# Half-width products in the recurrence, and another order of work in the last four turns

## The chip, the cores and the metric

The kernel runs on the 8 cores of one Trainium2 chip. Each core has TensorE (matrix products; PE and, for its weight loads, PEld in the rows), VectorE (DVE), ScalarE (ACT), GpSimd (POOL) and the DMA queue's engine SyncE (SP). Time is microseconds (us) on the device, of the slowest core. The cores don't exchange data: each computes the whole recurrence up to its own tokens.

## The reference

One step of a hybrid decoder layer for a prompt of 2048 tokens and 8 samples of 8 tokens. The part that the change touches is the delta-rule recurrence of 12 heads of size 64, and what is done to its output:

```python
def step(s, inp):
    r_t, w_t, k_t, v_t, kk_t, a_t = inp
    sa = jnp.einsum('bhvk,bhk->bhv', s, -kk_t)
    s = (s * w_t[:, :, None, :] + sa[..., None] * (kk_t * a_t)[:, :, None, :]
         + v_t[..., None] * k_t[:, :, None, :])
    return s, jnp.einsum('bhvk,bhk->bhv', s, r_t)
...
o = ((o - mean) * lax.rsqrt(var + GN_EPS)).reshape(b, t, D_RWKV) * ln_x_w + ln_x_b
bonus = jnp.sum(rh * kh * r_k, axis=-1, keepdims=True) * vh
o_rwkv = ((o + bonus.reshape(b, t, D_RWKV)) * g).astype(x.dtype)
```

`g` is a gate made of the input, and beside it a pooling mixer makes `o_pool`. Then come the branch products, `w_out` and the feed-forward part.

## The kernel before

It has three phases. Phase a projects the input (0 to about 430 us of the profiled execution), phase b does the recurrence (to about 1334 us), phase c the branches and the feed-forward part. Only phase b changes.

Phase b takes the tokens in chunks of 128: 16 chunks of the prompt (t = 0 to 15), of which the last two are the core's own and give outputs, then the 8 tokens of its sample (t = 16). `turns(body)` runs a body for t = 0 to 17 on every engine. A turn t does two things: the preparation of chunk t (products of keys among themselves, `ah` by its semaphore, lines L1173 and L1181; masking them on VectorE, L946 to L958; the inverse of a triangular matrix in levels, L1314, L1326 and L1332, with L981 on VectorE and L812 and L816 on ScalarE), and the finishing of chunk q = t - 1 with the state of the recurrence. Turns 0 to 13 are called early here; turns 14, 15 and 16 prepare chunks with outputs (`full(t)`), and turns 15, 16 and 17 finish such chunks (`outputs`). Turn 17 prepares nothing (n = 0).

Finishing chunk q is this chain:

- `inner` (L1347, L1348): the state's part, one product of 128 columns for each pair of heads with the block-diagonal state `sc`, and the part of `vt`, 12 products of 64 columns. In two parts, around the transposes of `vt` and `ket` (L1122).
- ScalarE copies it to `xu[:, 0]` (`take`, L879); `solve` (L1359) multiplies with the inverse `tt`; ScalarE copies the result to `xu[:, 1]`.
- `attend` (L1367 to L1369), for outputs alone: the state's part, the part of `xu` and the part of `vt` for each head, all after `us` (the copy to `xu[:, 1]`).
- `states` (L1381, L1383): 24 products of 64 by 64 columns; VectorE adds them to the state in `take_state` (L1052, two instructions of 64 partitions), GpSimd multiplies by the decay (`carry_state`, L716, semaphore `sn`), VectorE scales the state for the next chunk in `scale_state` (L1042, two instructions).
- For outputs: mean (`norm_mean`, L1066 to L1072, semaphore `oc`), variance (L884 on ScalarE, L1078), the power on GpSimd (L684, L686, semaphore `rs`), then L1082, L696 and L699 (`onb`), the gate (`gate`, L1396, and L1087), transposes and the mixer's product (`mixed`, L1122 and L1404), and the copies to `kept.o` (`finish`).

All engines run their instructions in the order in which they are written; semaphores alone join them. All four accumulators `pA` to `pD` are two banks of 512 columns; `inner`, `solve`, `attend`, `states` and `gate` all use `pD`, one after the other. `keep_clock` (L1117) issues products of zeros.

TensorE's records show each matmul of type f32 twice: one instruction is two pieces, so `solve`'s 12 instructions are 24 pieces.

## Time and profile before

| what | value |
|---|---|
| median of 3 runs | 1617.59 us (1617.58 to 1622.81) |
| the profiled execution's own time | 1620.12 us |
| its span, slowest core (core 1) | 1618.3 us (the 8 cores: 1605.7 to 1618.3) |
| PE busy | 1376.0 us, 85% |
| DVE busy | 1026.9 us, 63% |
| ACT busy | 673.0 us, 42% |
| POOL busy | 409.6 us, 25% |

Busy times are averages over stages with different limits. In a timeline row, the number in brackets is the idle time of the engine just before it, with what ended it; "issue" means that the profile shows no releaser. The granted clock of TensorE is 1.00 at 2.4 GHz and 0.50 at 1.2 GHz.

### The profile page before, as it was taken

The numbers are of one execution on the slowest core, as the hardware profiler recorded it, in microseconds if no ns is written. First come the engines' busy times: TensorE is split into PE (matmuls) and PEld (weight loads), VectorE is DVE, ScalarE is ACT, GpSimd is POOL, SyncE is SP. The second block draws the span as 40 slices with busy tenths as digits, with TensorE's granted clock in tenths as the row PEclk, the third lists the DMA queues.
The fourth block names the chain that finished last, engine by engine and source line by source line (L and its number), as shares of the span: only waits on it lengthen the run. The fifth ranks groups of instructions, "written<-read, shape, count | busy, mean of one in ns | idle before, by whom it ended". The sixth has DMA issues, their size and how long they took to land. (4 is left out here: it accounts for less than half of the span.)

```text
span 1618.3 us, 31966 instructions; the slowest of 8 cores (1605.7 to 1618.3 us)
## 1 busy us (share of the span) xinstructions
PE 1376.0 (85%) x13067; PEld 1250.6 (77%) x13067; DVE 1026.9 (63%) x2020; ACT 673.0 (42%) x1268; POOL 409.6 (25%) x314
## 2 busy tenths in 40 slices
PE   5989999999568888888888888888868668899996
PEld 5979999999557767777777677776756538799996
DVE  5655555696347777777777777777745317576752
ACT  4210101123136666556556665564615104444541
POOL 2100000266032233334332333343352230200001
PEclk9989999999869999999999999999987658799998
DMA  5521222165310000000000000011000037356650
GB/s 171 184 78 38 91 70 70 51 190 162 94 51 23 23 4 20 22 23 22 23 22 23 2 22 23 22 34 37 6 3 3 6 98 211 104 183 178 204 179 28
DMA packets 81583, 113.27 MB, mean 70 GB/s; under 512 B 13536, under 2 KB 65120, under 8 KB 81440
## 3 DMA queue, kind: packets, MB, share of 16 engines
q1 hardware_dynamic: 81440, 111.23, 22.9%
q8 instruction: 106, 1.74, 0.4%
q14 instruction: 37, 0.30, 0.1%
HBM read 92.60 MB, written 18.61 MB: 69 GB/s over the span
## 5 line engine op out<-in xcount | busy, mean ns | idle before, releaser
L63 PE MATMUL a_pp<-a_xh,a_wh 128*128 128x384 f32 (+2 forms) x824 | 264.0, 320 | 16.2 <-DVE a_wl L182 12.0
L64 PE MATMUL a_pp<-a_xl,a_wh 128*128 128x384 f32 (+2 forms) x824 | 262.4, 318 | 0.0
L65 PE MATMUL a_pp<-a_xh,a_wl 128*128 128x384 f32 (+2 forms) x824 | 262.1, 318 | 0.0
L981 DVE TENSOR_TENSOR b_x<-b_pB,b_lvl 128x512 f16<-128x512 f32 (+1 forms) x246 | 157.4, 673 | 66.4 <-PE b_pB L1314 64.9
L63 PEld LDWEIGHTS a_pp<-a_xh,a_wh 128*128 128x128 f32 x824 | 159.6, 194 | 17.4 <-issue 12.0
L64 PEld LDWEIGHTS a_pp<-a_xl,a_wh 128*128 128x128 f32 x824 | 159.4, 193 | 0.0
L65 PEld LDWEIGHTS a_pp<-a_xh,a_wl 128*128 128x128 f32 x824 | 159.3, 193 | 0.0
L1314 PE MATMUL b_pB<-b_t,b_ph 128*128 128x128 f16 (+1 forms) x984 | 92.4, 219 | 47.0 <-DVE b_x L981 25.3
L1559 DVE TENSOR_TENSOR c_wl<-k_masked,c_wh 128x1024 fp32r<-128x1024 f32 (+1 forms) x76 | 99.2, 1308 | 43.5 <-ACT c_wh L1516 41.6
L1516 ACT ACTIVATE c_wh<-k_masked 128x1024 fp32r<-128x1024 f32 (+1 forms) x76 | 85.5, 1127 | 83.7 <-PE c_pb L65 32.5
L1314 PEld LDWEIGHTS b_pB<-b_t,b_ph 128*128 128x128 f16 (+1 forms) x984 | 59.3, 97 | 75.8 <-DVE b_x L981 39.0
L812 ACT ACTIVATE b_t<-b_pA 128x512 f16<-128x512 f32 (+1 forms) x147 | 81.0, 551 | 68.5 <-PE b_pA L1326 65.1
L812 ACT ACTIVATE b_t<-b_pC 128x512 f16<-128x512 f32 (+1 forms) x147 | 85.4, 581 | 50.7 <-PE b_pC L1326 50.5
L364 DVE SCALAR_TENSOR_TENSOR a_out<-a_dif,a_mu,a_raw 128x384 f32<-128x384 f32 (+2 forms) x85 | 75.2, 885 | 31.4 <-DMA s_fm<-a_out 23.2
L741 POOL TENSOR_TENSOR b_rn<-b_rn,b_mhalf 128x12 f32<-128x12 f32 (+1 forms) x17 | 38.5, 2267 | 191.6 <-DVE b_rn L1020 191.6
L182 POOL TENSOR_TENSOR a_wl<-a_wraw,a_wh 128x1024 fp32r<-128x1024 f32 x29 | 72.7, 2525 | 49.9 <-ACT a_wh L178 49.8
L63 PE MATMUL c_pa<-k_o,c_wh 128*128 128x264 f32 x224 | 67.4, 301 | 11.1 <-DVE c_wl L1559 4.2
L249 POOL TENSOR_TENSOR a_rstd<-a_rstd,a_mhalf 128x3 f32<-128x3 f32 x6 | 6.0, 993 | 269.7 <-DVE a_rstd L321 269.7
L710 POOL TENSOR_TENSOR b_tt<-b_ph,b_w 128x512 f16<-128x512 f16 (+1 forms) x34 | 37.3, 1099 | 125.4 <-DVE b_ph L958 125.4
L178 ACT ACTIVATE a_wh<-a_wraw 128x1024 fp32r<-128x1024 f32 x38 | 39.4, 1056 | 70.3 <-DMA a_wraw<-in_w_in 64.9
L1496 POOL TENSOR_TENSOR c_rstd<-c_rstd,c_mhalf 128x3 f32<-128x3 f32 x3 | 2.6, 856 | 257.2 <-DVE c_rstd L1576 257.2
L345 DVE TENSOR_TENSOR a_raw<-a_pp,a_row 128x384 f32<-128x384 f32 (+1 forms) x65 | 34.3, 527 | 52.3 <-PE a_pp L65 52.2
(266 smaller groups left out, 3866.5 us busy)
## 6 DMA issues: line engine op xcount, KB each, us to landing
k_masked<-in_w_ffn_in SPq DMA_DIRECT2D x44, 512.0 KB, 3.8
a_wraw<-in_w_in SPq DMA_DIRECT2D x38, 512.0 KB, 4.8
b_fm<-s_fm SPq DMA_DIRECT2D x14, 832.0 KB, 4.9
k_masked<-in_w_ffn_out SPq DMA_DIRECT2D x16, 704.0 KB, 4.4
s_fm<-a_out SPq DMA_DIRECT2D x52, 192.0 KB, 2.0
a_xraw<-in_xT SPq DMA_DIRECT2D x16, 384.0 KB, 7.3
s_fm<-a_out SPq DMA_DIRECT2D x33, 128.0 KB, 1.8
k_masked<-in_w_branch SPq DMA_DIRECT2D x8, 512.0 KB, 6.1
```

Of the source, the lines that this page charges most:

```text
L63: pe.matmul(out, lhs[0], rhs[0], start=first, stop=False)
L64: pe.matmul(out, lhs[0], rhs[1], start=False, stop=False)
L65: return pe.matmul(out, lhs[1], rhs[0], start=False, stop=last)
L178: act.activation(slot(i)[0], wraw[:, i % NWRAW], ACT.Copy).then_inc(wh_done, 1)
L182: eng.tensor_tensor(slot(i)[1], wraw[:, i % NWRAW], slot(i)[0].bitcast(F32), ALU.subtract).then_inc(sem, 1)
L364: dve.scalar_tensor_tensor(out[:, b, 0:w], dif[:, 0:w], mu[:, s:s + 1], raw[:, b, 1:1 + w], ALU.mult, ALU.add).then_inc(mixed_done, 1)
L741: pool.tensor_tensor(rn[0:n, 1], rn[0:n, 0], mhalf[0:n], ALU.pow).then_inc(S["rn"], 1)
L812: act.activation(dst, src, ACT.Copy).then_inc(S["tc"], 1)
L981: dve.tensor_tensor(x16[0:n, hs, 0:n], bank(pB, g % 2, n), lb, ALU.mult).then_inc(S["xm"], 1)
L1314: mm = pe.matmul(o[0:n, 0:n], ph[0:n, k, 0:n], t16[0:n, k, 0:n], start=True, stop=True)
L1516: act.activation(wh[:, i % NSPLIT, 0:width(i)], raw_slot(i)[:, 0:width(i)], ACT.Copy).then_inc(wh_done, 1)
L1559: dve.tensor_tensor(wl[:, i % NSPLIT, 0:width(i)], raw_slot(i)[:, 0:width(i)], wh[:, i % NSPLIT, 0:width(i)].bitcast(F32), ALU.subtract).t ...
```

## The change

It has three parts.

**Half-width products.** `inner` and `solve` of chunks of 128 tokens, and the parts of `attend`, no longer write all 128 output partitions with one instruction of 64 columns; `half_columns` writes the upper and the lower 64 with one each. The state's part becomes `from_state`: for each head one product with its own 64 rows of `ar` and of the state, where there was one for each pair with a block-diagonal matrix. So `sc` halves, and even heads lie in the first bank of `pD`, odd ones in the second.

```diff
+            def from_state(p, u2, w, n):
+                for h in range(H):
+                    pe.matmul(pdh(p, h, n), ar[q_(h), u2, h // 2, w, 0:n], sc[q_(h), h // 2], start=h < 2, stop=False)
+            def half_columns(o, lhs, rhs, n, start, stop):
+                for c in (top, low) if n == P else (slice(0, n),):
+                    mm = pe.matmul(o[c], lhs[:, c], rhs, start=start, stop=stop)
+                return mm
...
-                    mm = pe.matmul(pdh(pD, k, n), tt[0:n, u2, k, 0:n], xu[0:n, 0, hc(k)], start=True, stop=True)
+                    mm = half_columns(pdh(pD, k, P), tt[0:n, u2, k], xu[0:n, 0, hc(k)], n, True, True)
```

**The state in one instruction.** `states` writes one bank of `pD`, and `take_state` and `scale_state` are one instruction of 128 partitions each.

```diff
-                for r in (top, low):
-                    added = pD[r, :, 0:384].rearrange("p c (b w) -> p c b w", b=3)[:, :, :, r]
...
+                added = pD[:, 0, 0:384].rearrange("p (b d) -> p b d", b=RB)
+                dve.tensor_tensor(st[:, z], sc[:], added, ALU.add).then_inc(S["dsa"], 1)
```

**The turns 15 to 17.** What `attend` can do without `xu` is done ahead of it (`attend_known`), into `pC` or `pA`; the bonus product moves ahead of it; `states` goes between the key products; GpSimd's `first_level` no longer stands behind the normalisation; the gate waits for `dsa` and not for `sn`; and for the sample, `from_state`, `inner` and `attend_known` move from turn 17 into turn 16. In turn 17 the gate and the mixer's products have other banks, `oc` is multiplied by `lnw` early (`weighted`), and the last addition is on VectorE.

```diff
+                        if outputs and h0 in (4, 6):
+                            pe.wait_ge(S["bets"], done(t))
+                            if h0 == 4:
+                                bonus(t, n)
+                            attend_known(pC, u2, range(3 * h0 - 12, 3 * h0 - 6), n2)
+                        if outputs and h0 == 8:
                             pe.wait_ge(S["us"], done(q))
-                            attend(u2, range(2 * h0 - 8, 2 * h0 - 4), n2)
+                            attend(pC, u2, n2)
+                        if outputs and h0 == 10:
+                            states(q, u2, n2)
...
                 else:
                     solve(q, u2, n2)
+                    keep_clock(pB, 3)
                     pe.wait_ge(S["us"], done(q))
-                    attend(u2, range(H), n2)
-                if two and not n:
+                    attend(pA, u2, n2)
+                    keep_clock(pB, 3)
+                    gate(q, u2, n2, pB)
                     states(q, u2, n2)
+                    keep_clock(pC, 8)
+                    mixed_windows(q, u2, n2, pC)
...
+                    else:
+                        pe.wait_ge(S["s0c"], done(t))
+                        pe.wait_ge(S["ol"], done(fx(q)))
+                        pe.wait_ge(S["pll"], done(fx(q)))
+                        from_state(pD, u, 0, n)
+                        inner(u, range(H), n)
+                        attend_known(pA, u, range(H), n)
...
-            def gate(q, u2, n2):
-                pe.wait_ge(S["sn"], done(q))
```

The order on TensorE in an early turn, from `inner` to the first rows behind `solve`. Before:

```order
L1347 MATMUL b_pD<-b_sc,b_ar 128x128
L1348 MATMUL b_pD<-b_vt,k_masked 128x64 x2
...
L1122 MATMUL b_pC<-b_ident,b_fm 128x128 x6
L1122 MATMUL b_pB<-b_ident,b_ke 128x128 x6
...
L1122 MATMUL b_pC<-b_ident,k_work 128x128 x6
L1181 MATMUL b_pA<-b_ar,k_work 128x128 x4
...
L1359 MATMUL b_pD<-b_xu,b_tt 128x64 x12
```

The first two rows stand three times ahead of the transposes of `vt` (`b_fm`) and `ket` (`b_ke`) and three times behind them. Now:

```order
L1377 MATMUL b_pD<-b_sc,b_ar 128x64 x12
L1382 MATMUL b_pD<-b_vt,k_masked 64x64 x12
L1131 MATMUL b_pC<-b_ident,b_fm 128x128 x6
L1131 MATMUL b_pB<-b_ident,b_ke 128x128 x6
L1382 MATMUL b_pD<-b_vt,k_masked 64x64 x12
L1131 MATMUL b_pC<-b_ident,k_work 128x128 x6
L1197 MATMUL b_pA<-b_ar,k_work 128x128 x4
...
L1382 MATMUL b_pD<-b_xu,b_tt 64x64 x24
```

All of the state's part now stands ahead of the transposes, and only half-width products behind them.

The order on TensorE in turn 15, from behind `solve` to the last key products (L1189 now). Now:

```order
L1189 MATMUL b_pB<-b_ar,b_ke 128x256 x2
L1292 MATMUL b_pC<-b_rk,b_sq 128x2 x6
L1377 MATMUL b_pC<-b_sc,b_ar 128x64 x12
L1382 MATMUL b_pC<-b_vt,k_masked 64x64 x12
L1189 MATMUL b_pA<-b_ar,k_work 128x256 x2
...
L1382 MATMUL b_pC<-b_xu,k_masked 64x64 x24
...
L1421 MATMUL b_pD<-b_xu,b_bet 64x64 x2
L1423 MATMUL b_pD<-b_vt,b_ket 64x64 x2
...
L1225 MATMUL b_pB<-b_ident,b_tt 128x128 x8
```

The bonus product (L1292, was L1188) and `states` (L1421, L1423) stood behind the last key product and, `states`, behind the transposes of `tt`; both are now among the key products.

The order on GpSimd in turn 15, from the bonus's factor `b_sq` on. Before:

```order
L679 TENSOR_TENSOR b_xu<-b_vt,b_bon 128x768
L682 TENSOR_TENSOR b_xu<-b_xu,b_lnb 128x768
L684 TENSOR_TENSOR b_mv<-b_mv,b_gneps 128x12
L686 TENSOR_TENSOR b_mv<-b_mv,b_mhalf 128x12
L710 TENSOR_TENSOR b_tt<-b_ph,b_w 128x512 x2
L746 TENSOR_TENSOR b_pl<-k_work,b_ph 128x512 x3
```

Now:

```order
L677 TENSOR_TENSOR b_sq<-b_fm,k_work 128x768
L718 TENSOR_TENSOR b_tt<-b_ph,b_w 128x512
L683 TENSOR_TENSOR b_xu<-b_vt,b_bon 128x768
L686 TENSOR_TENSOR b_xu<-b_xu,b_lnb 128x768
L718 TENSOR_TENSOR b_tt<-b_ph,b_w 128x512
L694 TENSOR_TENSOR b_mv<-b_mv,b_gneps 128x12
L696 TENSOR_TENSOR b_mv<-b_mv,b_mhalf 128x12
```

The two `first_level` products (`b_tt<-b_ph,b_w`) stand ahead of the variance's two rows.

## Rows read from the trace of the kernel before

**Rows 1.** Busy times by stretch: start:end, length, each engine's busy us (instructions), PEclk, DMA.

```profile
600.00:700.00 100.00, 85.16 (x1045) 72.68 (x1046) 75.27 (x134) 59.09 (x122) 36.90 (x24) 1.00 0.08 22
1200.00:1300.00 100.00, 72.80 (x782) 57.36 (x782) 40.75 (x121) 29.99 (x80) 32.34 (x50) 0.72 0.03 9
```

**Rows 2.** Timeline, start of an early turn: `ke` on GpSimd, `al` on VectorE.

```profile
740.50 2.34 POOL L736 TENSOR_TENSOR b_ke<-k_work,b_em 128x768 f32<-128x768 f32 x1 [0.65 <-ACT b_em L873]
743.58 0.94 DVE L934 TENSOR_TENSOR b_ar<-k_work,b_ep 128x768 f32<-128x768 f32 x1
```

**Rows 3.** Timeline, VectorE's waits and TensorE's behind them, one early turn.

```profile
701.53 0.45 DVE L951 COPY_PREDICATED k_work<-b_mask,b_pA 128x256 f32<-128x256 uint32 x1 [3.05 <-issue]
706.42 0.06 DVE L943 MEMSET b_pace<- 128x1 f32 x1 [0.51 <-PE b_pA L1181]
710.17 0.40 PE L1206 MATMUL b_pC<-b_ident,b_tt 128*128 128x128 f16 x4 [1.02 <-DVE b_tt L962]
713.51 1.11 DVE L1052 TENSOR_TENSOR b_st<-b_sc,b_pD 64x384 f32<-64x384 f32 x2
714.65 1.89 DVE L981 TENSOR_TENSOR b_x<-b_pB,b_lvl 128x512 f16<-128x512 f32 x3
```

**Rows 4.** Busy times by stretch: `inner`'s two parts, `solve`, `states`.

```profile
740.28:742.25 1.97, 1.94 (x18) 1.97 (x19) 1.82 (x2) 0.08 (x1) 1.75 (x1) 1.00 0.00 0
743.56:745.75 2.19, 2.19 (x23) 2.19 (x22) 0.96 (x2) 1.16 (x2) 0.00 (x0) 1.00 0.48 101
702.31:705.10 2.79, 2.79 (x26) 2.75 (x24) 2.71 (x9) 0.00 (x0) 1.16 (x1) 1.00 0.00 0
707.52:709.00 1.48, 1.48 (x50) 1.48 (x48) 1.41 (x4) 0.60 (x1) 1.48 (x2) 1.00 0.00 0
```

**Rows 5.** Timeline, key products of 64 rows, heads in alternation, and `solve` behind them.

```profile
701.32 0.61 PE L1181 MATMUL b_pB<-b_ar,k_work 64*128 64x128 f32 x8
701.77 0.61 PE L1181 MATMUL b_pB<-b_ar,b_ke 64*128 64x128 f32 x8
702.31 2.89 PE L1359 MATMUL b_pD<-b_xu,b_tt 128*128 128x64 f32 x24
```

**Rows 6.** Timeline, turns 14 and 15: VectorE behind `solve`, GpSimd, TensorE.

```profile
1122.82 0.30 DVE L946 COPY_PREDICATED k_work<-b_mask,b_pB 128x128 f32<-128x128 uint32 x1 [2.42 <-issue]
1177.75 1.81 POOL L675 TENSOR_TENSOR b_sq<-b_fm,k_work 128x768 f32<-128x768 f32 x1
1196.61 2.28 POOL L686 TENSOR_TENSOR b_mv<-b_mv,b_mhalf 128x12 f32<-128x12 f32 x1
1200.15 0.58 PE L1206 MATMUL b_pB<-b_ident,b_tt 128*128 128x128 f16 x4 [8.81 <-POOL b_tt L710]
1204.74 1.89 DVE L981 TENSOR_TENSOR b_x<-b_pB,b_lvl 128x512 f16<-128x512 f32 x3 [8.42 <-PE b_pB L1314]
1210.27 2.87 PE L1396 MATMUL b_pD<-b_wgate,b_sg 128*128 128x384 f32 x4 [3.00 <-POOL b_st L716]
1214.21 1.29 DVE L981 TENSOR_TENSOR b_x<-b_pB,b_lvl 128x512 f16<-128x512 f32 x2 [3.97 <-PE b_pB L1314]
```

**Rows 7.** Timeline, turn 16: key products' end, transposes of `tt`, gate, its use.

```profile
1266.76 1.00 DVE L1066 TENSOR_REDUCE b_mv<-b_pD 128x6 f32<-128x384 f32 x2
1273.88 0.35 PE L1206 MATMUL b_pB<-b_ident,b_tt 8*8 8x8 f16 x8 [7.11 <-POOL b_tt L710]
1281.15 2.93 PE L1396 MATMUL b_pD<-b_wgate,b_sg 128*128 128x384 f32 x4 [2.68 <-POOL b_st L716]
1285.54 0.93 DVE L1087 TENSOR_TENSOR b_on<-b_on,b_pD 128x768 f32<-128x768 f32 x1
```

**Rows 8.** Stretches of TensorE in turn 17 (`attend`), then timeline: mean, last gate, last transposes.

```profile
1306.68:1315.60 8.92, 8.91 (x60) 0.50 0.40 148
...
1315.63 1.01 DVE L1066 TENSOR_REDUCE b_mv<-b_pD 8x6 f32<-8x384 f32 x2 [21.05 <-PE b_pD L1369]
1331.99 0.53 PE L1122 MATMUL b_pD<-b_ident,b_on 8*128 8x8 f32 x6 [2.80 <-DVE b_on L1087]
```

More of the change, by code:

```diff
@@ L682, in body @@
                     pool.tensor_tensor(xu[0:n2, 0], xu[0:n2, 0], lnb[0:n2], ALU.add).then_inc(S["lb"], 1)
+                if n:
+                    first_level(t, 1, n)
+                if outputs:
+                    if not n:
+                        pool.wait_ge(S["oc"], done(fx(q)))
+                        pool.tensor_tensor(weighted[0:n2], oc[0:n2], lnw[0:n2], ALU.mult).then_inc(S["ow"], 1)
                     pool.wait_ge(S["var"], done(fx(q)))
@@ L687, in body @@
                 if n:
-                    for g in range(2):
-                        first_level(t, g, n)
                     for g in range(3):
@@ L693, in body @@
                     carry_state(q, u2, n2)
-                if outputs:
+                if outputs and n:
                     pool.wait_ge(S["onr"], done(fx(q)))
@@ L826, in body @@
                         head(t + 1)
+                    else:
+                        take(t, n, 0, "x", "xs")
                 else:
-                    take(q, n2, 0, "x", "xs")
                     take(q, n2, 1, "u", "us")
                     squares(q, n2)
-                    finish(q, n2)
+                    finish(q, n2, pC)
                 act.drain().then_inc(turn["act"], 1)
@@ L964, in body @@
                     norm_mean(q, n2)
-                if two and not n:
-                    take_state(q, u2, n2)
                 if outputs:
                     norm_var(q, n2)
+                if outputs and n:
+                    take_state(q, u2, n2)
                 if n:
@@ L985, in body @@
                             dve.tensor_copy(dst, src).then_inc(S["ttd"], 1)
-                        if l == 0 and two:
+                        if l == 0 and two and not outputs:
                             take_state(q, u2, n2)
@@ L1134, in body @@
                 outputs = two and full(q)
-                if two:
+                if two and n:
                     pe.wait_ge(S["s0c"], done(q))
-                    if n:
-                        pe.wait_ge(S["kn"], done(t))
+                    pe.wait_ge(S["kn"], done(t))
+                    from_state(pD, u2, 0, n2)
                     inner(u2, range(0, 6), n2)
@@ L1147, in body @@
                     turn6(lambda b: blk(pB, b, P, P, n), lambda b: ke[:, b, 0:n], n, "ket", True)
-                if two:
+                if two and n:
                     inner(u2, range(6, H), n2)
@@ L1184, in body @@
                     pe.wait_ge(S["bets"], done(t))
-                    if full(t):
-                        pe.wait_ge(S["rkp"], done(fx(t)))
-                        for b in range(RB):
-                            mm = pe.matmul(pC[0:n, 0, 2 * b:2 * b + 2], sq[:, b, 0:n], rk[:, b], start=True, stop=True)
-                        mm.then_inc(S["bonus"], 1)
+                    if full(t) and not outputs:
+                        bonus(t, n)
                 else:
                     solve(q, u2, n2)
+                    keep_clock(pB, 3)
                     pe.wait_ge(S["us"], done(q))
-                    attend(u2, range(H), n2)
-                if two and not n:
+                    attend(pA, u2, n2)
+                    keep_clock(pB, 3)
+                    gate(q, u2, n2, pB)
                     states(q, u2, n2)
+                    keep_clock(pC, 8)
+                    mixed_windows(q, u2, n2, pC)
                 if n:
@@ L1202, in body @@
                             pe.wait_ge(S["t2u"], done(t))
+                            if outputs:
+                                pe.wait_ge(S["oc"], done(fx(q)))
                         else:
@@ L1207, in body @@
                         mm.then_inc(S["t2"], 1)
-                        if two and g == (2 if full(t) else 1):
+                        if two and not outputs and g == (2 if full(t) else 1):
                             states(q, u2, n2)
@@ L1259, in body, with bonus @@
                 else:
-                    gate(q, u2, n2)
-                    mixed(q, u2, n2)
+                    mixed(q, u2, n2, pC)
                 pe.drain().then_inc(turn["pe"], 1)
+            def bonus(t, n):
+                pe.wait_ge(S["rkp"], done(fx(t)))
+                for b in range(RB):
+                    mm = pe.matmul(pC[0:n, 0, 384 + 2 * b:386 + 2 * b], sq[:, b, 0:n], rk[:, b], start=True, stop=True)
+                mm.then_inc(S["bonus"], 1)
             def head_sums(t):
```

119 lines of the change are left out of this document (62 added, 57 removed), and 2 rows, old and new, of the table S.

## The prediction

> **What bounds the kernel now.** I read the busy times by stretch first. In the early turns TensorE is busy 85 of 100 us at the full clock and VectorE 75 [rows 1]: neither is full, so the end is set by a chain that goes from engine to engine. Between 1200 and 1300 us (turns 15 and 16) TensorE is busy 73 of 100 us at a granted clock of 0.72 [rows 1]: there waits rule, and the 1.2 GHz level that follows them. So an edit is worth what it takes from the chain, not what it takes from busy time, and I followed the chain in the timeline of one early turn and of the last four.
>
> In an early turn three places are told apart. (1) From `inner` to the first key product TensorE works without a pause while VectorE has nothing: it stands idle for 3.05 us before its first mask [rows 3]. (2) After heads 0 to 3 VectorE waits another 0.51 us for the next key products, which stand behind `solve` [rows 3]. (3) From there VectorE is busy until `tt16` is done, and TensorE waits 1.02 us for it [rows 3]; after level 0 `take_state` stands directly ahead of level 1's masks (713.51 + 1.11, next row 714.65) [rows 3]. So both parts of a turn pass through these places.
>
> **The prices.** A piece of `inner` takes 1.97 us / 18 = 0.110 us, of `solve` 2.79 / 24 = 0.116 us. `states`, whose products already are 64 by 64 and alternate between the halves of the output partitions, takes 1.48 / 48 = 0.031 us [rows 4]. A half-width product has the same form (128 rows, 64 columns, halves in turn), so 0.031 us is the price I take; two of them are 0.062 where one was 0.116. Its bounds: 0.029 (the pieces can't get much cheaper than this row) and 0.058, at which halving gains nothing. For `from_state` (64 rows, 128 columns wide, 64 moving) no row has the form. Nearest are the key products, 64 rows in alternation with twice the moving columns: 0.45 us for 8 pieces, 0.056 us [rows 5]. I take that; the other end is 0.031. The first piece of `solve` starts 0.54 us after the last group of 8 [rows 5], so 0.09 us later than their pitch: that is what a change of form costs here, and an early turn gets five more of them, 0.45 us.
>
> The Trainium skill ("TensorEngine Tiling (Array Packing)", Key Properties) says that a change of tiling mode drains the engine; the 0.09 us of that row is what such a drain costs here, and it is why I don't book `inner`'s whole gain. "TensorE: Matmul & The Clock Gate" (LDWEIGHTS) says that a weight load takes as long as its columns over 1.2 GHz, whatever the rows: by it a piece of `from_state` with 128 columns would cost 0.107 us, 24 of them 2.6 us and an early turn 1.2 us more than below. The key products load 128 columns each in 0.056 us, so the row decides against it.
>
> **An early turn, with the sum.** `inner` before: 1.97 + 2.19 = 4.16 us [rows 4]. Now 24 x 0.056 + 24 x 0.031 = 2.1 us in the first part, 0.74 us in the second, and 0.3 to 0.45 us for changes: 3.2 to 3.3 us. The first part does not get shorter, which costs nothing: the `ket` transposes wait for `ke` anyway, done on GpSimd at 740.50 + 2.34 = 742.84 [rows 2], as the first part and `vt` end. The gain is in the second part, and its floor is `al` at 743.58 + 0.94 = 744.52 [rows 2], well ahead of the key products, which start at about 746.4. I book 1.0 us (0.6 to 1.3). `solve` gets 48 x 0.031 = 1.5 us, 1.3 us less; of these VectorE only waited 0.51 us [rows 3], the rest lies under its masks: 0.5 us. `take_state` is 1.11 us in two instructions of 64 partitions [rows 3]; VectorE's time goes with the elements of a partition, so one instruction with 384 is 0.55 us, and 0.55 us are gained on the path. `scale_state` saves as much, but beside the products of the next head (L1276), which TensorE does at that time: nothing. Sum 2.05 us, for 13 turns (1 to 13): **26.7 us** (16 to 33).
>
> **Turn 14** finishes an early chunk while it prepares one with outputs. `al` is later there, so `inner` gains nothing; but VectorE waits 2.42 us behind `solve` [rows 6], and gets 1.3 us back, plus 0.55 us of `take_state`: **1.9 us**.
>
> **Turn 15.** Up to the last mask I expect no gain. TensorE saves 1.3 us on `solve` and some 2.7 us on `attend` (60 pieces of 0.112 become 24 x 0.056 + 96 x 0.031), but takes `states` in (1.5 us); and the bonus product, which now stands ahead of `attend_known`, has to wait for GpSimd's `b_sq`, done at 1177.75 + 1.81 = 1179.56 [rows 6] behind the pooling windows. Key products 2 and 3 are through by 1177, so that TensorE stands for some 2.5 us: what queues behind is all of `attend_known` and heads 4 to 11. The gain comes after. Before, TensorE waits 8.81 us, to 1200.15, for `first_level`, which GpSimd does behind the variance's power (1196.61 + 2.28, then 1.1 us) [rows 6]. Now it waits only for VectorE, whose last row there is at 1196.16 + 0.16; `take_state` (0.55) goes ahead of it, so TensorE goes on at about 1196.8. `states` (2.1 us behind the transposes) is gone from this place. Level 0's first mask, at 1204.74 [rows 6], comes 5.6 us earlier. Then 1.11 us of `take_state` is not there, and the gate waits no longer 3.00 us for `sn` [rows 6] but runs at once beside L1082: of the 9.47 us between 1204.74 and 1214.21 [rows 6] some 3.1 us go. With 0.5 us of `scale_state`: **9.2 us** (5 to 12).
>
> **Turn 16** is the same with 8 tokens of its own. Key products are short, so TensorE's work is the path: `inner`, `solve` and `attend` save 5.6 us, `states` puts 1.5 us in: the mean, at 1266.76 [rows 7], starts 6 us earlier, since it no longer waits for the last `attend`. The transposes at 1273.88 (7.11 us idle) [rows 7] lose GpSimd's 2.9 us and come 8.4 us earlier, level 0 without the 2.7 us of `states` 10.8 us, and the gate at 1281.15 (2.68 us idle) [rows 7] 14 us. From here `onb` takes over as what is late: mean, power on GpSimd (2.3), L1082 (1.0), L696 and L699 (1.8 each) run unchanged, and L1087 at 1285.54 [rows 7] comes 12.7 us earlier. With 0.55 us of `scale_state`: **13.3 us** (9 to 15).
>
> **Turn 17.** `from_state`, `inner` and the known part of `attend` now run in turn 16, behind `finish`, where nothing covers them: they are not hidden, they are only done once in a cheaper form. At 1.2 GHz the 60 pieces of `attend` take 8.92 us [rows 8], 0.12 to 0.15 each. Moved work: 48 pieces of `from_state` at 0.055 to 0.13 and 48 of 0.11 to 0.13, 8 to 12 us; I take 9.5. Then products, `keep_clock`, `solve`, `keep_clock`, 24 pieces of `attend`: 9.5 us again. Before it is 22 us from 1293.5 to the mean at 1315.63 [rows 8]: 3 us gained. From the mean to the last transposes at 1331.99 [rows 8] is 16.4 us: mean, square, variance (4.2), behind `take_state` 1.1, power 2.5, L1082 1.6, L696, L699 1.8 each, L1087. The reordered tail has `lnw` beside the variance and 1 us of VectorE in place of L699: the gate's product is ready 10 us behind the mean, but TensorE with `keep_clock`, gate, `states` and 8 more `keep_clock` at 1.2 GHz is busy for 11.2 us: 5.2 us gained. Together **8.2 us** (4 to 14).
>
> Sum: 26.7 + 1.9 + 9.2 + 13.3 + 8.2 = 59.3 us. Against the profiled execution's own 1620.1 us this is 1560.8; it stands 2.5 us above the median of the runs, so 1558 us. Phases a and c don't change; the weight loads of phase c are issued with turn 17 and have 20 us left.
>
> **The rivals.**
> - *Half-width products at full price* (0.058 a piece, drains or the array not shared). Then `solve` and `inner` gain nothing, `inner` loses the changes: an early turn keeps 0.3 us, turn 14 0.6, turns 15 to 17 some 24 us: 29 us less, 1589 us. For it: `solve` has the same left operand as before; against: `states` [rows 4]. 0.08.
> - *The shift is met by another wait*: the early turn is caught by `vt`'s copy, GpSimd's `first_level` or the key norms, or the bonus's wait in turn 15 costs its gain. Early turns keep 1.2 us, the rest 28: 1574 us. Speaks for it: four engines hand over within 1 us of each other. 0.17.
> - *The clock comes up in the last turns*: with 14 `keep_clock` products and no 7 us pauses, turns 16 and 17 run at 2.4 GHz. From [rows 8] half of some 20 us: 10 us more, 1548 us. 0.12.
> - *The clock falls in the early turns* (the slower side): less product work between `inner` and `states`, and halves of the array. At 1.2 GHz the first key product comes 2.2 us later and `solve` pushes the next by 3.3 us more, some 6.5 us a turn, 13 turns, 85 us: 1640 us. It decides from 4.6 us a turn. Against it: no pause of TensorE in an early turn grows beyond some 1.5 us, and 1.48 us of half-width products leave the clock at 1.00 [rows 4]. 0.03.
> - *No effect worth telling*, all gains behind other waits: within 0.5% (8 us), which is about what a measurement of this kernel can tell from no change. 0.02.
>
> The forecast gets 0.58, its own range 1550 to 1567. The range that takes in the two nearest rivals is 1545 to 1579; 1589 and the slower side stay out. Faster by over 0.5%: 0.95, same 0.02, slower 0.03.
>
> **What would show it.** Right: VectorE's 3.05 us ahead of its first mask falls to about 2, the 0.51 us is gone, half-width pieces stand 0.031 us apart, `take_state` is one row of 0.55 us; in turn 15 a wait of TensorE for GpSimd's `b_sq` ahead of the bonus, and the 8.81 us down to 5; in turn 16 L1087 waits for GpSimd's last addition. Wrong: a granted clock under 1.00 in the early turns, half-width pieces of 0.05 us and more, or a turn that starts as late as before although `states` ended earlier.

## The result, and the profile after

The changed kernel takes 1597.95 us (median, 1595.57 to 1599.6), the kernel before on the same chip 1620.2 us: a ratio of 0.986 (95% interval 0.983 to 0.989). A repetition on another chip gave 0.989 (0.987 to 0.991). It is faster, as forecast, but by 22 us and not by 60: 1558 us with a range up to 1579 us missed it. Ratios here leave out executions in which a die ran disturbed and medians don't, so where the two differ, the ratio is the one to read.

To see where the time went I cut every core's trace into turns, from one start of GpSimd's power for the key norms (L741 before, L749 after) to the next. All 8 cores, medians in us:

| | before | after | gain | forecast |
|---|---|---|---|---|
| 13 early turns, sum | 600.4 | 606.6 | -6.2 | 26.7 |
| turn 14 | 56.0 | 56.3 | -0.3 | 1.9 |
| turn 15 | 79.4 | 74.4 | 5.0 | 9.2 |
| turns 16 and 17, to phase c | 100.7 | 78.3 | 22.4 | 21.5 |

Turns 16 and 17 together gave what was forecast, turn 15 about half. The early turns, which should have given 27 us, cost 6. They come mainly in two kinds: 34 of the 104 early turns of the 8 cores took 44.8 us and 50 took 47.9 us, where before all but a few took 46.1. The rest lie between. In all, 62 are more than 1 us above 44.8.

**The early turn, at either clock.** Two turns in the timeline (start, duration, engine and line, count; idle before and who ended it). First core 5, the slowest:

```profile
600.64 0.38 PE L1282 MATMUL b_pC<-b_tt,b_x 128*128 128x128 f16 x4 [1.35 <-DVE b_tt L1017]
...
601.91 2.25 PE L1377 MATMUL b_pD<-b_sc,b_ar 64*128 64x64 f32 x24 [0.23 <-issue]
604.09 1.55 PE L1382 MATMUL b_pD<-b_vt,k_masked 128*64 128x64 f32 x24
605.57 1.54 PE L1131 MATMUL b_pC<-b_ident,b_fm 128*128 128x128 f32 x6
606.90 1.49 PE L1131 MATMUL b_pB<-b_ident,b_ke 128*128 128x128 f32 x6
608.32 1.40 PE L1382 MATMUL b_pD<-b_vt,k_masked 128*64 128x64 f32 x24
610.45 0.71 PE L1197 MATMUL b_pA<-b_ar,k_work 64*128 64x128 f32 x8
```

Then core 3:

```profile
635.26 1.56 PE L1377 MATMUL b_pD<-b_sc,b_ar 64*128 64x64 f32 x24 [0.23 <-issue]
636.74 0.92 PE L1382 MATMUL b_pD<-b_vt,k_masked 128*64 128x64 f32 x24
637.59 0.88 PE L1131 MATMUL b_pC<-b_ident,b_fm 128*128 128x128 f32 x6
638.31 0.82 PE L1131 MATMUL b_pB<-b_ident,b_ke 128*128 128x128 f32 x6
639.06 0.92 PE L1382 MATMUL b_pD<-b_vt,k_masked 128*64 128x64 f32 x24
640.71 0.71 PE L1197 MATMUL b_pA<-b_ar,k_work 64*128 64x128 f32 x8
...
642.69 1.62 PE L1382 MATMUL b_pD<-b_xu,b_tt 128*64 128x64 f32 x48
647.60 0.40 PE L1225 MATMUL b_pB<-b_ident,b_tt 128*128 128x128 f16 x4 [1.53 <-POOL b_tt L718]
650.56 0.40 PE L1225 MATMUL b_pC<-b_ident,b_tt 128*128 128x128 f16 x4 [1.02 <-DVE b_tt L970]
```

From the turn's first product to the first key product it is 8.54 us on core 5 and 5.45 on core 3: the same rows, and 3.1 us between them. The stretches say why. Core 5, around the start of this turn and over a hundred us (columns as in [rows 1]):

```profile
590.00:601.90 11.90, 9.97 (x119) 7.61 (x118) 7.71 (x16) 9.99 (x26) 4.08 (x2) 1.00 0.00 0
601.90:608.70 6.80, 6.79 (x67) 6.24 (x68) 4.19 (x3) 1.15 (x3) 2.42 (x1) 0.55 0.05 8
608.70:640.00 31.30, 25.39 (x402) 21.29 (x401) 23.99 (x49) 18.73 (x35) 11.34 (x9) 0.99 0.10 28
600.00:700.00 100.00, 84.17 (x1139) 70.48 (x1141) 71.70 (x129) 57.58 (x119) 36.61 (x24) 0.92 0.07 19
```

The granted clock is 1.00 (2.4 GHz) up to the turn's end, nearly all at the 1.2 GHz level for the next 6.8 us, in which TensorE is busy 6.79 us, and then back. In [rows 1] the same hundred us were at 1.00. The fall begins behind a pause of 1.35 us, three `keep_clock` products and a pause of 0.23 us. The kernel before has the same ahead of a turn's first product (core 1) and keeps its clock:

```profile
692.89 0.38 PE L1256 MATMUL b_pC<-b_tt,b_x 128*128 128x128 f16 x4 [1.35 <-DVE b_tt L1009]
693.11 0.81 PE L1117 MATMUL b_pB<-b_zeros,b_ident 128*128 128x512 f16 x3
694.16 0.46 PE L1347 MATMUL b_pD<-b_sc,b_ar 128*128 128x128 f32 x2 [0.23 <-issue]
```

**What an early turn gains with the clock up.** VectorE in the same turn of core 3:

```profile
641.91 0.44 DVE L959 COPY_PREDICATED k_work<-b_mask,b_pA 128x256 f32<-128x256 uint32 x1 [2.43 <-issue]
647.83 1.38 DVE L966 TENSOR_TENSOR b_ph<-k_work,b_twice 128x512 f16<-128x512 f32 x1
649.25 1.26 DVE L970 TENSOR_TENSOR b_tt<-b_ph,b_w 128x512 f16<-128x512 f16 x1
653.90 0.54 DVE L1062 TENSOR_TENSOR b_st<-b_sc,b_pD 128x384 f32<-128x384 f32 x1
654.37 1.88 DVE L989 TENSOR_TENSOR b_x<-b_pB,b_lvl 128x512 f16<-128x512 f32 x3
```

Against [rows 3]: to the first mask 0.7 us are gained (VectorE's idle time 2.43 for 3.05 us, and a little on the row before it). From the first mask to the last transposes of `tt16` it is 8.65 us now (641.91 to 650.56) and was 8.64 (701.53 to 710.17): nothing. From there to level 1's masks 3.81 us for 4.48: 0.67 us. Together 1.4 us, where I had 2.05. The wait of 0.51 us behind `solve` is gone, as forecast, and the third `ph` row, behind it, takes 1.38 us. In the kernel before it took 0.89 us (the `tt16` row behind it took 1.26 us there as well):

```profile
707.92 0.89 DVE L958 TENSOR_TENSOR b_ph<-k_work,b_twice 128x512 f16<-128x512 f32 x1
```

**Turn 15.** TensorE on core 5, then the stretch behind the wait, then the mean of the own chunk:

```profile
1173.87 1.56 PE L1377 MATMUL b_pD<-b_sc,b_ar 64*128 64x64 f32 x24 [0.23 <-issue]
1186.07 2.53 PE L1292 MATMUL b_pC<-b_rk,b_sq 128*128 128x2 f32 x12 [2.73 <-POOL b_sq L677]
1188.53 2.83 PE L1377 MATMUL b_pC<-b_sc,b_ar 64*128 64x64 f32 x24
1208.11 1.01 PE L1225 MATMUL b_pB<-b_ident,b_tt 128*128 128x128 f16 x8 [5.40 <-DVE b_bon L980]
```

```profile
1186.00:1196.20 10.20, 10.13 (x92) 9.02 (x92) 1.70 (x7) 0.00 (x0) 4.39 (x3) 0.51 0.15 10
```

```profile
1201.61 1.01 DVE L1075 TENSOR_REDUCE b_mv<-b_pC 128x6 f32<-128x384 f32 x2
```

The forecast wait for `b_sq` is there (2.73 us for "some 2.5"), and the wait ahead of the transposes fell from 8.81 us [rows 6] to 5.40 (I had 5). What I did not count is that behind the wait the clock is at 1.2 GHz for 10 us: from_state takes 2.83 us instead of 1.56, and the mean comes 27.7 us after the turn's first product, where I expected no more than the 23.0 us of before (1167.51 to 1190.54).

**Turns 16 and 17**, core 5, against [rows 7, 8]:

```profile
1277.39 0.95 DVE L1096 TENSOR_TENSOR b_on<-b_on,b_pD 128x768 f32<-128x768 f32 x1 [1.41 <-POOL b_on L707]
1302.09 1.01 DVE L1075 TENSOR_REDUCE b_mv<-b_pA 8x6 f32<-8x384 f32 x2 [8.21 <-PE b_pA L1382]
```

```profile
1311.81 0.53 PE L1131 MATMUL b_pC<-b_ident,b_on 8*128 8x8 f32 x6 [2.11 <-DVE b_on L1096]
```

The gated product of turn 16 waits for GpSimd's last addition, as forecast. From there to the mean of the sample it is 24.7 us (30.1 before), and from this to the last transposes 9.7 us (16.4 before): 12.0 us for turn 17, of which I had 8.2; turn 16 gave the rest of the 22.4, 10.4 for the 13.3 forecast.

### The profile page after: what moved, and what is told of

It reads as the page before. It is cut to its first block and busy times, and to the rows that moved or that the text cites. A ratio compares the mean times of both kernels' runs of the same rounds, so it can differ in the third digit from the quotient of the medians.

```text
span 1593.7 us, 34171 instructions; the slowest of 8 cores (1563.1 to 1593.7 us)
## 1 busy us (share of the span) xinstructions
PE 1369.3 (86%) x14185; PEld 1239.0 (78%) x14185; DVE 1010.8 (63%) x1986; ACT 675.4 (42%) x1268; POOL 406.8 (26%) x313
## 5 line engine op out<-in xcount | busy, mean ns | idle before, releaser
L749 POOL TENSOR_TENSOR b_rn<-b_rn,b_mhalf 128x12 f32<-128x12 f32 (+1 forms) x17 | 38.5, 2267 | 188.3 <-DVE b_rn L1034 188.3
L271 ACT ACTIVATE a_xraw<-a_xraw 128x3072 f32<-128x3072 f32 (+2 forms) x6 | 15.1, 2513 | 123.1 <-DVE a_xl L306 123.1
```

Of the source, the lines that this page charges most:

```text
L749: pool.tensor_tensor(rn[0:n, 1], rn[0:n, 0], mhalf[0:n], ALU.pow).then_inc(S["rn"], 1)
```

## The experiments

Three theories of the clock stood against each other. F (form): halves and 64-row products at the turn's start count for less. A (amount): TensorE has too little to do, in whatever form. T (timing): it hangs on the length of a turn. Each variant's early turns in one table: the shortest turn that recurs, how many of the 104 are over 1 us longer, the median of the sums of 13, and the ratio to the kernel before, measured beside it.

The column "falls" counts where the granted clock leaves 1.00 in these turns of the 8 cores. All of these falls lie at three places: at the turn's start (0.35 to 1.0 us behind its first product), in mid-turn (12.2 to 18.4 us behind it, from the transposes of `tt16` on) and at the 64-row levels (7.8 to 11.7 us ahead of the next turn's first product, where 4 + 2 `keep_clock` products stand in the kernel before). In the changed kernel the turns of 47.9 us have 6.8 us at the lower level from the start on. A fall in mid-turn costs less there: 0.4 us where it lasts 3.4 us, 1.4 us where it lasts 6.8 us. So a turn can lose its clock and not count as longer.

| kernel | turn | longer | 13 turns | ratio (95%) | falls: start / mid-turn / levels |
|---|---|---|---|---|---|
| before | 46.1 | 6 | 600.4 | 1 | 2 / 5 / 0 |
| changed | 44.8 | 62 | 606.6 | 0.986 (0.983 to 0.989) | 57 / 20 / 0 |
| changed, again | 44.8 | 63 | 604.4 | 0.989 (0.987 to 0.991) | 59 / 13 / 0 |
| inner whole | 45.5 | 24 | 605.2 | 0.980 (0.970 to 0.989) | 24 / 41 / 0 |
| inner and solve whole | 45.5 | 16 | 598.3 | 0.977 (0.971 to 0.984) | 16 / 0 / 0 |
| pad ahead of key products | 45.6 | 21 | 604.2 | 0.978 (0.971 to 0.986) | 21 / 41 / 0 |
| wait ahead of nt filled | 44.7 | 4 | 582.4 | 0.966 (0.959 to 0.973) | 0 / 19 / 0 |
| mid-turn wait filled | 44.8 | 43 | 597.6 | 0.980 (0.975 to 0.985) | 43 / 0 / 0 |
| before, without 4 + 2 | 45.2 | 60 | 603.8 | 1.006 (1.004 to 1.009) | 3 / 5 / 57 |
| before, 5 for 4 + 2 | 45.2 | 63 | 606.2 | 1.005 (1.002 to 1.007) | 0 / 6 / 62 |
| nt filled, b_sq first | 44.7 | 5 | 583.0 | 0.965 (0.963 to 0.968) | 0 / 21 / 0 |
| the same, tail filled | 44.7 | 5 | 583.2 | 0.966 (0.963 to 0.969) | 0 / 22 / 0 |
| nt filled, b_sq first, without 4 + 2 | 45.4 | 80 | 610.7 | 0.985 (0.983 to 0.986) | 0 / 80 / 104 |
| that, with 6 + 5 elsewhere | 45.4 | 63 | 603.2 | 0.981 (0.979 to 0.982) | 0 / 0 / 104 |
| b_sq first, low_part later | 43.6 | 53 | 577.4 | 0.960 (0.958 to 0.963) | 0 / 53 / 0 |
| that, mid-turn wait filled | 43.6 | 0 | 567.0 | 0.957 (0.955 to 0.959) | 0 / 0 / 0 |

**Form or amount.** Three edits of the changed kernel. The first two make products whole again in the early turns alone:

```diff
-                for c in (top, low) if n == P else (slice(0, n),):
+                for c in (top, low) if n == P and not whole else (slice(0, n),):
```

> The changed kernel with one step taken back in the early turns: the products of inner with the chunk's own part (lhs m3, moving vt) are whole again, 24 pieces of 128 columns in place of 48 halves; from_state and solve stay as changed. By the price rows a turn then takes 1.2 us more at the full clock, 46.0 for 44.8 us. Theory F (form): the clock falls at a turn's start because the products there are halves and 64-row ones, which count for less; then most of the fall goes, the 13 early turns take 598 us where the slowest core had 608, and the kernel 1588 us. Theory A (amount: TensorE has less to do in a turn, whatever the form): the same direction, since 1.2 us of work come back. Theory T (timing: the fall hangs on the length of the turn or on where it lies): length comes near to that of before, so again no fall. If the fall stays: 1598 + 15 = 1613 us, and the form of inner has nothing to do with it.

> As the run before, and solve's products whole as well in the early turns; from_state (64 rows) and the single take_state stay. A turn at the full clock then takes about 46.3 us. Theories F, A and T: clock at 1.00 in all early turns but for an odd one, 602 us for the 13, 1592 us in all. If the 24 products of 64 rows of from_state alone bring the fall: 6.8 us at 1.2 GHz in most turns still, 1620 us.

The third leaves the halves and adds work that nobody needs:

```diff
+                    if two and not full(t):
+                        keep_clock(pA, 4)
                     for h0 in range(0, steps(t), 2):
```

> The changed kernel with its half-width forms, and 4 keep_clock products (128 x 128, 512 moving, half precision) ahead of the first key product of each early turn: 0.87 us of TensorE work which nothing needs, on the path. Turn at the full clock 45.7 us. Theory A (amount) and theory T (length): the fall goes, 594 us for the early turns, 1584 us. Theory F (form of the products at the turn's start): they come before the padding as they did, the clock falls as often, 1598 + 11 = 1609 us.

Measured: 62 long turns become 24, 16 and 21. The padding, with all products halved, removes as many as whole products of `inner` do: it does not take whole products to remove them. None of the three removes all, so the times lie between the two sides of each expectation. A turn with `inner` whole is 45.5 us long, and 0.7 us, not 1.2, is what halving it gave. And with `solve` whole as well it is 45.5 again: at the full clock halving `solve` gave nothing. It cost something: with `inner` whole and `solve` halved there are 41 falls in mid-turn, with both whole none, and the 13 turns are 6.9 us shorter. The turn is 45.5 us at the full clock in both, so here its length is not the cause; the wait in mid-turn is 1.53 us with the halves and 0.58 us with `solve` whole.

**Where the work is missing.** The same amount in two waits of TensorE, one just ahead of the turn's start and one in mid-turn:

```diff
                         if g == 2:
+                            if early(t):
+                                keep_clock(pB, 5)
                             pe.wait_ge(S["ttf"], done(3 * t))
```

> The changed kernel with 5 keep_clock products in the wait of 1.35 us ahead of the last group of the nt products, in each early turn: 1.08 us of work that nobody waits for, just ahead of the turn's start where the clock falls. The turn's own chain stays 44.8 us. Theory A (amount): no fall, 13 x 44.8 = 582 us for the early turns where the slowest core had 608, so 1572 us. Theories F (form) and T (turn length): nothing changes, 1598 us.

```diff
                         else:
+                            if g == 1 and early(t):
+                                keep_clock(pC, 5)
                             pe.wait_ge(S["t2t"], done(2 * t + g))
```

> The changed kernel with 5 keep_clock products in each early turn as in the run that filled the wait ahead of the last nt products, but put elsewhere: into the wait of 1.5 us ahead of the second group of transposes of tt16, some 15 us after the place where the clock falls and 30 us ahead of the next one. Same amount in a turn, no length. If a turn's whole amount counts: no falls, 44.7 us turns, 1573 us. If it is the work just ahead of the turn's start and in it (place): the clock falls as in the changed kernel, 1598 us.

The first left 4 long turns of 104, nearly all others 44.7 us: 582.4 us for the 582 of theory A, and 1574 us for the kernel, where it said 1572. (The kernel before took 1628 us beside it; 0.966 of the 1620.2 us above is 1565.) All falls at the turn's start are gone, and those in mid-turn stayed, 19 of them. The turn's length did not change and neither did the forms, so neither brings the fall by itself. That they play no part is not shown: the three edits above lengthen the turn by 0.7 to 0.8 us as they add work, and none of the runs makes `from_state` whole, whose products of 64 rows are what TensorE does when the clock falls. With `inner` and `solve` whole, 16 falls at the start are left, where the kernel before has 2. A stretch of early turns in that kernel, core 3, is back at the clock of [rows 1]:

```profile
600.00:700.00 100.00, 86.89 (x1303) 72.12 (x1304) 75.45 (x142) 59.65 (x120) 36.42 (x24) 1.00 0.11 27
```

The second, the same five products some 12 us behind the turn's start, left 43 long turns. It removed all 20 falls in mid-turn, where it stands, and left 43 of the 57 at the start. Each filler clears its own place: what counts is work near the place.

**The fall in the kernel before.** If amount is the cause, it must be possible to bring the fall about there, without halving a product:

```diff
                                 pe.wait_ge(S["ssc"], done(t + 1))
-                                keep_clock(pD, 4 - 2 * g)
```

> The kernel before, whole-width forms and all, without the 4 + 2 keep_clock products that each early turn has between its 64-row levels. They lie under VectorE's casts, so that the turn stays 46.1 us at the full clock; TensorE has 1.3 us less to do in it, all of them products that nobody waits for. Theory A (the amount of TensorE work around the turn's end and start): the clock falls in many early turns now, 3.1 us each, 5 to 10 of 14 on the slowest core: 1618 + 15 to 31, say 1640 us. Theory F (form of the products of inner, from_state and solve): nothing changed in form, no fall, 1618 us. Theory T (length of the turn): length unchanged, 1618 us.

60 long turns of 104, where the kernel before had 6, and 1.006 (1.004 to 1.009): slower, by less than I wrote, because I had the cover wrong. Without the six products the turn with the clock up is 45.2 us and not 46.1, so they did stand on the path, for 0.85 us; the falls then cost more than this. 57 falls begin right where the products were taken out, now ahead of `head_rates`, where the kernel before has none (core 3: the stretch, and the row that took 1.60 us at the full clock):

```profile
628.50:635.50 7.00, 6.82 (x44) 6.51 (x45) 2.35 (x4) 4.55 (x15) 0.96 (x1) 0.51 0.00 1
```

```profile
629.34 2.92 PE L1290 MATMUL b_pD<-b_fm,b_wiclr 64*128 64x128 f32 x12
```

So whole-width forms don't protect. The turn is 0.9 us shorter here too, but that does not explain the place: no kernel that keeps the six products has a fall at the levels, with turns from 43.6 to 46.1 us. Then this kernel again, with the 5 products in the later wait:

> The kernel before, with the 4 + 2 keep_clock products between the 64-row levels taken out and 5 put into the wait ahead of the last nt products. Without them the clock fell in most turns (1632 us for 1624). Theory A: the 5 products in the later wait bring the clock back, turns of 45.25 us all through, 13 x 0.85 = 11 us less than the kernel before, 1612 us. If the place doesn't matter or 1.08 us are too little: 1632 us as without.

It did not: 63 long turns, and 62 falls at the levels. Five products some 7 us later do not stand in for six there. The same in the changed kernel, with the later wait filled and `b_sq` first (below), and then with more filler elsewhere:

> The run with the filled wait and the earlier b_sq, without the 4 + 2 keep_clock products between the 64-row levels. In the kernel before, taking these out made a turn at the full clock 0.85 us shorter (45.25 for 46.1 us) and brought half-clock turns. Here the 5 products in the later wait are in place. If these are enough to hold the clock: 43.9 us a turn, 11 us less, 1555 us. If the amount ahead of the turn's start is now too small (theory A: 1.3 us out, 1.08 in): half-clock turns come back, 3.1 us each, 1566 to 1590 us.

> As the run before without the 4 + 2 products, but 6 in the wait ahead of the last nt products and 5 in the wait ahead of the second group of transposes. If the amount over the whole turn also helps: fewer half-clock turns than in that run, towards 1555 us; if only what stands near the turn's start counts, the same as that run within 5 us.

80 and 63 long turns, and no turn of 43.9 us at all: with the six products out the clock falls at the levels in every turn (104 of 104, in both), and in the first of them 80 times in mid-turn too. Core 3 there:

```profile
597.00:604.00 7.00, 7.00 (x47) 6.71 (x46) 1.65 (x3) 5.26 (x15) 0.92 (x1) 0.51 0.01 2
621.00:624.50 3.50, 3.24 (x48) 2.79 (x44) 2.34 (x3) 0.71 (x2) 3.00 (x3) 0.51 0.02 5
```

The products in the later wait guard the turn's start (no fall there in either), those at the 64-row levels guard the levels, those in the mid-turn wait guard mid-turn (80 falls without them, none with them), and none can do another's work.

**Turn 15.** GpSimd's `b_sq` ahead of the pooling windows, with the filled wait kept:

```diff
-                if outputs:
-                    mix_windows(q, u2, n2)
                 if n and full(t):
                     pool.wait_ge(S["km"], done(t))
                     pool.tensor_tensor(sq[:, :, 0:n], fm[:, 0:RB, 0:n], km[:, :, 0:n], ALU.mult).then_inc(S["rkp"], 1)
+                if outputs:
+                    mix_windows(q, u2, n2)
```

> Two edits: the 5 keep_clock products ahead of the last nt products, and GpSimd's product for the bonus (b_sq) moved ahead of the pooling windows. In turn 15 TensorE then doesn't wait 2.73 us for b_sq, and without this pause what follows (bonus, from_state, attend_known) stays at the full clock or loses less of it: the mean comes 2.7 us earlier if only the wait goes, up to 7 us with the clock. 1574 - 3 to 7 = 1567 to 1571 us. The windows end 1.8 us later, which nothing waits for until turn 15's end. Rival: VectorE's masks (12 heads, 0.9 us each) bind, and the gain is under 2 us: 1573 us.

Turn 15 takes 66.7 us in place of 73.0 (the filled wait alone) and 79.4 (before): 6.3 us, the upper end. There is no wait, and on 7 of the 8 cores what follows runs at the full clock up to the mean; from the turn's first product to the mean it is 21.75 us (core 3; 27.7 in the changed kernel):

```profile
1146.51 1.56 PE L1379 MATMUL b_pD<-b_sc,b_ar 64*128 64x64 f32 x24 [0.23 <-issue]
1157.33 1.50 PE L1294 MATMUL b_pC<-b_rk,b_sq 128*128 128x2 f32 x12
1158.76 1.55 PE L1379 MATMUL b_pC<-b_sc,b_ar 64*128 64x64 f32 x24
```

```profile
1168.26 1.01 DVE L1075 TENSOR_REDUCE b_mv<-b_pC 128x6 f32<-128x384 f32 x2
```

Then products in the longer waits of the tail (`fill` is `keep_clock` into the bank that it is given):

```diff
                     if full(t):
+                        fill(*((pD[:, 1], 16 if n == P else 7) if outputs else (pC[:, 1], 8)))
                         pe.wait_ge(S["bonc"], done(fx(t)))
```

> As the run before, and keep_clock products in TensorE's waits ahead of the transposes of tt16 in turns 14 (2.76 us, 8 products), 15 (5.4 us, 16 products) and 16 (3.65 us, 7 products). If the pauses are what makes the clock fall there: the half-clock pieces at these three places (6.8 us in turn 14, some 7 in turn 15) go, turns 14 and 15 gain 1 to 3 us each and turn 16 some 3: 1563 us. Rival: in turn 16 TensorE stays at 1.2 GHz since its own work there is short whatever is filled in, and 7 products at 0.43 us fill just the wait: 1567 us; if the clock is down already where the products begin, they take 0.43 us each and delay the transposes, and it is 1 to 3 us slower than the run before.

No gain: 0.966 for 0.965, and turn 15 is 2.0 us longer. They queue behind the last key products, and 0.7 us into them the clock falls all the same (core 3); at the lower level the 16 fill more than the wait and hold up the transposes:

```profile
1161.26 5.30 PE L1126 MATMUL b_pD<-b_zeros,b_ident 128*128 128x512 f16 x16 [2.70 <-DVE k_masked L955]
1166.40 0.61 PE L1231 MATMUL b_pB<-b_ident,b_tt 128*128 128x128 f16 x8
```

**Where the half microsecond behind `solve` went.** In the trace of the changed kernel `low_part` runs on GpSimd from just before VectorE's third `ph` row (core 3):

```profile
644.26 1.15 POOL L718 TENSOR_TENSOR b_tt<-b_ph,b_w 128x512 f16<-128x512 f16 x1 [6.47 <-DVE b_ph L966]
646.39 1.16 POOL L718 TENSOR_TENSOR b_tt<-b_ph,b_w 128x512 f16<-128x512 f16 x1 [0.97 <-DVE b_ph L966]
647.50 4.02 POOL L754 TENSOR_TENSOR b_pl<-k_work,b_ph 128x512 f16<-128x512 f32 x3
```

```diff
                 if n:
+                    pool.wait_ge(S["t2u"], done(t))
                     for g in range(3):
                         low_part(t, g, n)
```

> The run with the filled wait and the earlier b_sq (1566 us), and one wait more on GpSimd: low_part (three products, 4.0 us, which only the residual at the turn's end reads) starts after VectorE's last tt16 product. In the changed kernel's early turns VectorE's third ph row takes 1.38 us where the first two take 0.69, and the tt16 row behind it 1.26 us where the same row takes 0.42 in turns 14 and 15: both run beside low_part. Theory P (the two engines get in each other's way, so that what halving solve gave was lost in these rows): both rows fall to 0.69 and 0.42 us, a turn is 1.5 us shorter, 43.2 us, 20 us in 13 turns: 1546 us. Rival: the rows are long for another reason (the third group's data), nothing changes, 1566 us; or low_part's delay makes TensorE wait for it at the residual, 4 us later than needed: it has some 20 us of slack there, so no.

Theory P holds. VectorE and GpSimd in that kernel, core 3:

```profile
607.80 0.69 DVE L967 TENSOR_TENSOR b_ph<-k_work,b_twice 128x512 f16<-128x512 f32 x1
608.52 0.42 DVE L971 TENSOR_TENSOR b_tt<-b_ph,b_w 128x512 f16<-128x512 f16 x1
```

```profile
609.03 3.38 POOL L755 TENSOR_TENSOR b_pl<-k_work,b_ph 128x512 f16<-128x512 f32 x3 [1.51 <-DVE b_tt L971]
```

1.5 us of VectorE's path were spent beside an operation that nobody waited for, and GpSimd's own three products fall from 4.02 to 3.38 us. The Trainium skill ("SBUF — State Buffer", SBUF: two separate sides) says that VectorE and GpSimd share a pair of ports as an exclusive lock, held for a whole instruction, also when a VectorE operation with two SBUF inputs meets a GpSimd operation that reads SBUF. The trace agrees: the row that came 0.3 us into a GpSimd product took 0.69 us longer than alone, about what was left of that product (1.13 - 0.33 us). In the kernel before it came 0.8 us into one and took 0.20 us longer. Of the 20 us expected only 6 to 8 came (0.960 for 0.965): the turn is 43.6 us, 1.1 us less and not 1.5, and every second one is 45.1, for now the clock falls in mid-turn 53 times (21 before this edit), behind the wait of 1.53 us for GpSimd. The stretch there, core 3:

```profile
607.90:611.40 3.50, 3.50 (x58) 3.38 (x57) 1.01 (x2) 0.75 (x2) 2.37 (x3) 0.51 0.02 5
```

That gave the last test: the mid-turn filling, which in the changed kernel had cleared mid-turn alone, while most falls lay at the start.

> The kernel with the filled wait, the earlier b_sq and the later low_part (1559 us), and 5 keep_clock products in the wait of 1.53 us ahead of the second group of transposes. In that kernel every second early turn has 3.4 us at 1.2 GHz (45.1 us in place of 43.6), just behind this wait. If what stands just ahead of the fall decides: no half-clock piece in the early turns, 43.6 us each, 6 x 1.5 = 9 us less, 1550 us. If these products in mid-turn do nothing, as they did little in the changed kernel: 1559 us. If they hold up the transposes of the third group or states: 0.1 to 0.3 us a turn more, 1562 us.

No early turn of 104 is long; all take 43.5 to 43.8 us. Core 0 over nearly all of them:

```profile
500.00:1080.00 580.00, 524.96 (x7487) 424.26 (x7485) 429.40 (x820) 369.33 (x764) 211.75 (x146) 1.00 0.08 22
```

No fall is left in them. The ratio is 0.957 (0.955 to 0.959), the fastest kernel of this study: 1552.6 us by its median, beside 1601.3 for the changed kernel in the same comparison. The halves are all still in it.

> The changed kernel itself, once more. If its half-clock turns belong to the kernel and not to one execution: most cores again have runs of four to six early turns of 47.9 us with others of 44.8 between them, and the ratio to the kernel before is again 0.986. If they were an accident of that execution: turns of 44.8 us all through, 0.970.

63 long turns again, in runs of up to ten in a row: the pattern belongs to the kernel.

## Why the prediction was wrong

- **Wrong: the clock in the early turns.** The step that failed is the sum for an early turn, which puts nothing down for the clock, with the rival "the clock falls in the early turns" at 0.03. It happened: 50 of 104 turns lost 3.1 us each and 20 more 0.4 to 2.0 us, not the 6.5 I gave it, so the kernel did not get slower; but 27 us of gain became a loss of 6, which is 33 of the 38 us by which the sum missed (59.3 forecast, 20.9 by the table); 25 of the 33 are the clock (606.6 against 13 turns of 44.75), 8 the size of the gain at the full clock. My two arguments against it were of the wrong kind. "No pause of TensorE grows beyond some 1.5 us" is true (the longest are 1.35 and 1.53 us), and it did not protect: the clock fell behind pauses that the kernel before has too. That 1.48 us of `states` leave the clock at 1.00 [rows 4] shows that a little light work is harmless where the work around it is dense, not that more can be taken away. What should have warned me stands in the code: `keep_clock` products at three places of each early turn, and 85 us of busy time in 100 [rows 1] with the clock at 1.00. I cut some 2.2 us of products out of a turn (0.9 in `inner`, 1.3 in `solve`) and asked only about the chain.
- **Right: the price of a half-width product.** Stretches of core 3: `from_state` (24), half of `inner` (24), `solve` (48).

```profile
635.26:636.74 1.48, 1.48 (x24) 1.42 (x24) 1.36 (x2) 0.05 (x1) 1.29 (x1) 1.00 0.07 17
636.74:637.59 0.85, 0.85 (x26) 0.78 (x24) 0.85 (x1) 0.00 (x0) 0.85 (x1) 1.00 0.00 0
642.69:644.24 1.55, 1.55 (x50) 1.48 (x48) 1.47 (x5) 0.00 (x0) 0.00 (x0) 1.00 0.16 47
```

  0.032 us a piece in `solve` and 0.035 in `inner` for 0.031 forecast, and 0.062 for `from_state`, for which I took 0.056. The rival of full price is out.
- **Early turn at the full clock: 1.4 us, not 2.05.** `inner` 0.7 for 1.0, within its bounds. `solve` 0 for 0.5: the wait went, and came back as a longer row beside GpSimd's `low_part`; this is the rival "the shift is met by another wait", though in a shape I had not named, an engine's port and not its queue. `take_state` 0.67 for 0.55. In 13 turns 8 us are missing.
- **Turn 14: -0.3 us, not 1.9.** Cores whose clock held had 54.0 to 54.7 us, 1.3 to 2 less than before; the others 56.3.
- **Turn 15: 5.0 us, not 9.2.** Both waits came out near their size. What they did to the clock behind them was missing from the sum: with the `b_sq` wait away, and nothing else changed, the turn gave 6.3 us more. (The "some 2.7 us" saved on `attend` should read 2.4: 60 x 0.112 = 6.7 us, against 24 x 0.056 + 96 x 0.031 = 4.3. The 9.2 us don't use it.)
- **Turns 16 and 17: 22.4 us, 21.5 forecast**, by two errors that cancel: 10.4 for 13.3, and 12.0 for 8.2.

That lost clock is what ate the gain is shown: with one filler in the wait ahead of `nt` the 13 turns fall from 606.6 to 582.4 us. That the amount of TensorE's work near a place decides whether the clock falls there is shown from both sides. Work added clears its own place (57 falls to 0 at the start; 20 to 0 and 53 to 0 in mid-turn), work taken away brings them (0 to 57 at the levels, in a kernel without halves), and the same work elsewhere does little. Filler in a wait adds work and takes the pause away in one, and the runs don't wholly tell these apart. For the work itself speak the padding, which stands in no wait (57 falls at the start to 21), and the six products taken out of the levels, where 0.85 of their 1.3 us became a shorter turn and not a pause.

What stays open is which part of the change brought the falls at the turn's start. The products in the 23 us ahead of it are the same in both kernels and have the same pauses. What differs is `from_state` at the start itself, the products taken out later in the turn and so most of a turn before, and the turn's length, and no run changes one of these alone. Nor is it known why long turns come in a row (six on four cores of this execution) and another core has four in all; the same kernel on another chip shows the same mixture on other cores.

## What to carry to other kernels

Where a kernel carries products that only keep the clock up, it stands near the point where the clock falls, and each product that is taken out of TensorE has to be counted against that, also when it was off the path. Price it where it is taken out, as each filler here guarded its own place alone, and look for the fall in stretches of a few microseconds, turn by turn and core by core, for the mean clock (0.94 to 0.92) hides it. The cure is cheap where a wait stands just ahead of the fall, since the filler costs nothing in it; it does not help from elsewhere, and on the path it costs its own time. A wait that goes away gives its time only if the next rows stay as short as they were: on VectorE look what GpSimd is doing beside them.

## What the runs showed of the hardware

- TensorE's granted clock stayed at 1.2 GHz over a stretch in which it was busy 6.79 of 6.80 us; it had fallen 0.35 to 1.0 us behind the turn's first product, behind pauses of 1.35 and 0.23 us. The same pauses, with other products behind them and longer turns, left it at 2.4 GHz in all but 2 of 104 turns of the kernel before.
- Filler cleared the falls at its own place and no others: in the wait ahead of the start 57 became 0 and mid-turn kept 19 of 20; in mid-turn 20 became 0 and the start kept 43 of 57.
- A VectorE operation with two SBUF inputs that begins during a GpSimd one took 1.38 us for 0.69, and 1.26 for 0.42; the three GpSimd operations went from 3.38 us together to 4.02.
- Five whole `keep_clock` products of 0.22 us in a turn of 44.7 us moved the whole kernel by 2%.
- In the kernel before, six such products, put in to hold the clock, cost 0.85 us of each turn's path, and were worth it: without them it is 0.6% slower.
